# Cross-attention of head pair 0 placed between token tiles of the second query projection, in a one-core encoder layer

### What does this kernel compute?

```python
def cross_attend(h, mem_k, mem_v, w_cq, g_cq, w_co):
    b, t, _ = h.shape
    q = rmsnorm((h @ w_cq).reshape(b, t, X_HEADS, X_HEAD_DIM), g_cq)      # 4 heads of 256
    s = jnp.einsum('bqhd,bkhd->bhqk', q, mem_k.astype(q.dtype)).astype(jnp.float32) * (X_HEAD_DIM ** -0.5)
    p = jax.nn.softmax(s, axis=-1).astype(q.dtype)
    o = jnp.einsum('bhqk,bkhd->bqhd', p, mem_v.astype(q.dtype)).reshape(b, t, X_WIDTH)
    return o @ w_co

def layer_tail(x, mem_k, mem_v, g_cross, w_cq, g_cq, w_co, g_ffn, w_pq, sub_keys1, sub_keys2, expert_u, expert_v):
    x = x + cross_attend(rmsnorm(x, g_cross), mem_k, mem_v, w_cq, g_cq, w_co)
    return x + peer_ffn(rmsnorm(x, g_ffn), w_pq, sub_keys1, sub_keys2, expert_u, expert_v)
```

### What was edited?

The prompt's units of head pair 0 no longer wait for the second query projection: in loop steps 0 to 4 TensorE projects tile m of unit 13, transposes that tile's queries of head pair 0, computes the scores of unit m, and then the probabilities and values of earlier units. Transposes of head pair 1 and of the sample tile stand in steps 4 to 6, the pad of `QX` before the first sample unit (step 6). The attention units have a new order: p00 p01 p02 p03 p10 p11 s0 p12 s1 p13 s2 ... s7 (before: p00 p10 s0 ... s7 and six prompt units). ScalarE and VectorE do the norm of unit 13 tile by tile in the same steps. The first half of the transposed queries moves to where `v_tm` was. The first three tiles of output projection unit 14 stand in the loop's last three steps.

```diff
-        cqT = at(QK, KT, T)
+        cqT = (at(V5, KT // 2, T), at(QK, KT // 2, T))
...
-        XU = spread([("p", hp, qt) for qt in range(PT_TILES) for hp in range(2)])
+        XU = [("p", 0, qt) for qt in range(PT_TILES)] + [("p", 1, 0), ("p", 1, 1), ("s", 0, 0), ("p", 1, 2), ("s", 1, 0),
+                                                         ("p", 1, 3)] + [("s", b, 0) for b in range(2, DEC_B)]
+        QTURNS = {m: [(m, 0)] for m in range(PT_TILES)}
+        QTURNS |= {4: [(0, 1), (1, 1)], 5: [(2, 1), (3, 1)], 6: [(NT - 1, 0), (NT - 1, 1)]}
... TensorE
-            for t in range(NT):
-                project(13, hT, "cq", t)
-            for t in range(NT):
-                pe.wait_ge(hn["cq"][3], NT + t + 1)
-                for g in range(2):
-                    ps, done = open_group(pe, ("cqT", t, g))
...
+            def turn_queries(t, g):
+                pe.wait_ge(hn["cq"][3], NT * g + t + 1)
+                ps, done = open_group(pe, ("cqT", t, g))
...
+            def project_crossed(t):
+                for m, (kind, a, qt) in enumerate(XU):
+                    if (qt == t and kind == "p") or (kind == "s" and t == NT - 1):
+                        drained(pe, "xo", m)
+                project(14, hT, "co", t)
+
+            for m in range(len(XU) + 4):
+                if m < NT:
+                    project(13, hT, "cq", m)
+                for t, g in QTURNS.get(m, ()):
+                    turn_queries(t, g)
                 if m < len(XU):
                     x_scores(m)
                 if 2 <= m < len(XU) + 2:
                     x_probs(m - 2)
-                if m >= 3:
+                if 3 <= m < len(XU) + 3:
                     x_values(m - 3)
                 if m >= 4 and XU[m - 4][0] == "s":
                     x_turn(m - 4)
-            for t in range(NT):
...
-                project(14, hT, "co", t)
+                if m > len(XU):
+                    project_crossed(m - len(XU) - 1)
+            for t in range(3, NT):
+                project_crossed(t)
... ScalarE
+            def query_square(i):
+                u, t = 12 + i // NT, i % NT
+                dst = cq_tm[:, t, (u - 12) * 512:(u - 11) * 512]
                 ahead(u, t)
                 full(act, "w", 11, NT - 1)
...
+                copy_out(dst, "cq", u, t, scale=1.0 / USCALE)
+                drained(act, "cq", u, t)
+                if i >= 2:
+                    act.wait_ge(hn["cq"][1], i - 1)
+                act.activation(sq[:, i % 2, :], dst, ACT.Square).then_inc(hn["cq"][0], 1)
+
+            def query_root(i):
+                act.wait_ge(hn["cq"][1], i + 1)
+                act.activation(hn_rs[:, i % 2, 0:2], hn_ss[:, i % 2, 0:2], ACT.Sqrt, scale=1.0 / 256, bias=eps_sb)\
+                   .then_inc(hn["cq"][2], 1)
+
+            for i in range(NT + 1):
+                if i < NT:
+                    query_square(i)
+                if i:
+                    query_root(i - 1)
+            act.wait_ge(outs["v"], 16)
...
-            for m in range(len(XU) + 2):
+            for m in range(len(XU) + 3):
+                if m < NT:
+                    query_square(NT + m)
+                    query_root(NT + m)
+                for t, g in QTURNS.get(m, ()):
+                    if g == 1:
+                        full(act, "cq", 13, NT - 1)
+                    copy_out(cqT[g][:, :, t * P:(t + 1) * P], "cqT", t, g)
                 if m < len(XU):
                     x_exp(m)
... VectorE (query_sum and query_norm hold head_norm's instructions for one tile)
+            def pad_queries():
+                for g in range(2):
+                    drained(dve, "cqT", NT - 1, g)
+                link(dve, dve.memset(QX, 0.0), dve_step)
+                for g in range(2):
+                    ins = dve.tensor_copy(QX[:, 4 * g:4 * g + 4, :, 0:DEC_T],
+                                          cqT[g][:, :, SEQ:T].rearrange("p c (b t) -> p c b t", b=DEC_B))
+                    if g == 0:
+                        link(dve, ins, dve_step)
+                ins.then_inc(qx_s, 1)
...
             for m in range(len(XU) + 3):
+                if m < NT:
+                    query_sum(NT + m)
+                    query_norm(NT + m)
+                if m == max(QTURNS):
+                    pad_queries()
                 if m < len(XU):
                     x_max(m)
```

More of the change, by code:

```diff
@@ L326, in peer_stream_step @@
         SMU = spread([("p", h, qt) for qt in range(PT_TILES) for h in range(AH)])
-        XU = spread([("p", hp, qt) for qt in range(PT_TILES) for hp in range(2)])
+        XU = [("p", 0, qt) for qt in range(PT_TILES)] + [("p", 1, 0), ("p", 1, 1), ("s", 0, 0), ("p", 1, 2), ("s", 1, 0),
+                                                         ("p", 1, 3)] + [("s", b, 0) for b in range(2, DEC_B)]
+        QTURNS = {m: [(m, 0)] for m in range(PT_TILES)}
+        QTURNS |= {4: [(0, 1), (1, 1)], 5: [(2, 1), (3, 1)], 6: [(NT - 1, 0), (NT - 1, 1)]}
+        assert XU.index(("s", 0, 0)) == max(QTURNS)
         def values_key(unit, name, m):
@@ L611, in _ @@
                 project_normed(12, hT, "cq", "cross", t)
-            for t in range(NT):
-                project(13, hT, "cq", t)
-            for t in range(NT):
-                pe.wait_ge(hn["cq"][3], NT + t + 1)
-                for g in range(2):
-                    ps, done = open_group(pe, ("cqT", t, g))
[L618 to L621, removed]
+            def turn_queries(t, g):
+                pe.wait_ge(hn["cq"][3], NT * g + t + 1)
+                ps, done = open_group(pe, ("cqT", t, g))
+                for j in range(4):
+                    mm = pe.transpose(ps[:, j * P:(j + 1) * P], cq_tm[:, t, (4 * g + j) * P:(4 * g + j + 1) * P],
+                                      ident)
+                mm.then_inc(done, 1)
             def x_scores(m):
@@ L633, in x_scores @@
                         for d in range(2):
-                            mm = pe.matmul(ps[:, i * NMEM:(i + 1) * NMEM], cqT[:, 4 * a + 2 * i + d, qt * P:(qt + 1) * P],
+                            mm = pe.matmul(ps[:, i * NMEM:(i + 1) * NMEM], cqT[a][:, 2 * i + d, qt * P:(qt + 1) * P],
                                            mkT[:, 4 * a + 2 * i + d, :], start=(d == 0), stop=(d == 1))
@@ L684, in x_turn @@
                 mm.then_inc(done, 1)
-            for m in range(len(XU) + 3):
+            def project_crossed(t):
[8 more added lines that the diff above has]
+                    turn_queries(t, g)
                 if m < len(XU):
@@ L694, in _ @@
                     x_turn(m - 4)
-            for t in range(NT):
-                for m, (kind, a, qt) in enumerate(XU):
-                    if (qt == t and kind == "p") or (kind == "s" and t == NT - 1):
-                        drained(pe, "xo", m)
-                project(14, hT, "co", t)
+                if m > len(XU):
+                    project_crossed(m - len(XU) - 1)
+            for t in range(3, NT):
+                project_crossed(t)
             project_then_norm(15, hT, "co", "ffn")
@@ L1200, in _ @@
             norm_stats("cross", lambda t: act.wait_ge(x_mix, NT + t + 1))
-            def cq_free(u, t):
+            def query_square(i):
+                u, t = 12 + i // NT, i % NT
+                dst = cq_tm[:, t, (u - 12) * 512:(u - 11) * 512]
                 ahead(u, t)
                 full(act, "w", 11, NT - 1)
[L1204 to L1208, removed]
+                copy_out(dst, "cq", u, t, scale=1.0 / USCALE)
[13 more added lines that the diff above has]
+            act.wait_ge(outs["v"], 16)
             def x_exp(m):
@@ L1222, in x_exp @@
                 ins.then_inc(free, 1)
-            for m in range(len(XU) + 2):
+            for m in range(len(XU) + 3):
[6 more added lines that the diff above has]
+                    copy_out(cqT[g][:, :, t * P:(t + 1) * P], "cqT", t, g)
                 if m < len(XU):
                     x_exp(m)
-                if m >= 2:
+                if 2 <= m < len(XU) + 2:
                     if m >= SM + 2:
@@ L1570, in _, with query_sum, query_norm @@
             residual("w", 10, x_mix, "cross")
[L1571 to L1577, removed]
+            def query_sum(i):
+                dve.wait_ge(hn["cq"][0], i + 1)
+                dve.tensor_reduce(hn_ss[:, i % 2, 0:2], sq[:, i % 2, :].rearrange("p (h d) -> p h d", h=2), AX.X, ALU.add)\
+                   .then_inc(hn["cq"][1], 1)
+            def query_norm(i):
+                u, t = 12 + i // NT, i % NT
+                v = cq_tm[:, t, (u - 12) * 512:(u - 11) * 512].rearrange("p (h d) -> p h d", h=2)
+                root = hn_rs[:, i % 2, 0:2]
+                dve.wait_ge(hn["cq"][2], i + 1)
+                link(dve, dve.reciprocal(root, root), dve_step)
+                link(dve, dve.tensor_tensor(v, v, root.unsqueeze(2).to_broadcast([P, 2, 256]), ALU.mult), dve_step)
+                dve.tensor_tensor(v, v, gcq.unsqueeze(1).to_broadcast([P, 2, 256]), ALU.mult)\
+                   .then_inc(hn["cq"][3], 1)
```

(8 more changed lines are left out.)

### What did one profiled run look like?

How to read it: one execution, slowest core, us unless ns; L and a number is a source line. 1 busy time by engine, 2 the same in 40 slices (tenths; PEclk the granted TensorE clock), 3 DMA queues, 4 the chain that set the end, 5 groups by cost and what they waited for, 6 DMA issues and landing times.

```text
span 2487.1 us, 36434 instructions
## 1 busy us (share of the span) xinstructions
PE 2321.9 (93%) x14820; PEld 1400.0 (56%) x14820; DVE 1394.4 (56%) x2531; ACT 1049.9 (42%) x1352; POOL 824.6 (33%) x509
## 2 busy tenths in 40 slices
PE   6996777899898979999999999999999999999999
PEld 3443453544646757777777777777744444444444
DVE  5235256836545996657768555020037777777773
ACT  5444623435332234446565656454322333333332
POOL 2423203132032123332323232233345665566400
PEclk9997766999999989999999999999999999999999
DMA  4322307432522014345556565734477888888853
GB/s 162 112 101 85 102 20 262 167 135 69 203 70 92 11 64 138 127 136 169 188 165 192 160 196 168 268 131 137 145 272 296 328 301 300 308 338 338 338 228 136
DMA packets 200551, 445.06 MB, mean 179 GB/s; under 512 B 18417, under 2 KB 83970, under 8 KB 192194
## 3 DMA queue, kind: packets, MB, share of 16 engines
q1 hardware_dynamic: 168562, 326.26, 38.0%
q0 software_dynamic: 31824, 116.48, 12.7%
HBM read 358.40 MB, written 84.02 MB: 178 GB/s over the span
## 4 chain that ended last, share of the span: by engine, by line
PE 61%; DMA 16%; DVE 12%; ACT 5%; issue 3%; SPq 2%; POOL 1%; DVEq 0%; ACTq 0%
PE banks L742 29%; PE banks L376 14%; DMA arena<-g_dram 10%; PE banks L782 8%; DMA arena<-u_t 4%; PE banks L716 2%; DVE arena L1753 2%; DVE arena L1735 1%; ACT arena L1269 1%; DVE arena L1739 1%; PE banks L763 1%; SPq L838 1%; DVE arena L1742 1%; ACT arena L1072 1%; DMA arena<-mv_c 1%
## 5 line engine op out<-in xcount | busy, mean ns | idle before, releaser
L742 PE MATMUL banks<-arena 128*128 128x320 f16 x6144 | 843.6, 300 | 13.7 <-issue 13.7
L742 PEld LDWEIGHTS banks<-arena 128*128 128x128 f16 x6144 | 601.0, 98 | 246.6 <-issue 14.1
L782 PE MATMUL banks<-arena 128*128 128x512 f16 x3072 | 664.1, 379 | 5.3 <-DVE arena L1742 4.5
L996 POOL TENSOR_TENSOR arena<-arena 128x1024 f16<-128x1024 f32 x128 | 287.4, 2247 | 673.5 <-ACT arena L1261 673.5
L782 PEld LDWEIGHTS banks<-arena 128*128 128x128 f16 x3072 | 300.1, 98 | 369.1 <-DVE arena L1742 6.9
L376 PE MATMUL banks<-arena 128*128 128x512 f16 x1632 | 367.1, 388 | 18.6 <-POOL arena L892 11.8
L892 POOL TENSOR_TENSOR arena<-arena 128x2048 f16<-128x2048 f32 x40 | 163.0, 4081 | 391.6 <-ACT arena L1029 391.3
L376 PEld LDWEIGHTS banks<-arena 128*128 128x128 f16 x1632 | 162.1, 100 | 219.3 <-issue 24.2
L1735 DVE TENSOR_TENSOR arena<-arena 128x512 f32<-128x512 f32 x128 | 87.8, 686 | 342.0 <-DMA arena<-g_dram 341.8
L1277 ACT ACTIVATE arena<-arena 128x1024 f16<-128x1024 f32 x128 | 134.7, 1053 | 308.4 <-DMA arena<-v_t 225.2
L1252 ACT ACTIVATE arena<-banks 128x640 f32<-128x640 f32 x128 | 90.3, 705 | 330.9 <-PE banks L742 330.8
(11 more groups left out here) (217 smaller groups left out, 2095.8 us busy)
## 6 DMA issues: line engine op xcount, KB each, us to landing
arena<-u_t SPq DMA_DIRECT2D x128, 512.0 KB, 3.8
arena<-v_t SPq DMA_DIRECT2D x128, 512.0 KB, 8.4
g_dram<-arena SPq DMA_DIRECT2D x128, 320.0 KB, 2.4
w_dram<-arena SPq DMA_DIRECT2D x16, 2048.0 KB, 10.0
arena<-w_dram SPq DMA_DIRECT2D x32, 1024.0 KB, 5.1
arena<-g_dram SPq DMA_DIRECT2D x128, 256.0 KB, 9.5
arena<-w_in SPq DMA_DIRECT2D x12, 1024.0 KB, 5.1
arena<-bias_p POOLq DMA_DIRECT2D x32, 256.0 KB, 3.1
```

Source lines behind the costliest of these rows:

```text
L742: mm = pe.matmul(PS[:, 2 * (n % 2) + i, 0:320], u16[:, n % RING, a, kk, :], b[:, kk, 320 * i:320 * i + 320], start=(kk == 0 and x == 0), s ...
L782: mm = pe.matmul(PS[:, g, :], a16[:, m % YRING, a, t * P:(t + 1) * P], v16[:, m % YRING, b, half * 512:(half + 1) * 512], start=(m == 0 an ...
L996: pool.tensor_tensor(u16[:, n % RING, 1, :, :].rearrange("p k e -> p (k e)"), ust[:, n % RING, :, :].rearrange("p k e -> p (k e)"), u16[:, ...
```

### How long did it take before?

| | |
|---|---|
| time, median of 3 runs | 2488.24 us (2485.5 to 2492.74) |
| profiled execution | 2488.88 us |
| its span | 2487.1 us |
| TensorE (PE) busy | 2321.9 us, 93% |
| VectorE (DVE) busy | 1394.4 us, 56% |
| ScalarE (ACT) busy | 1049.9 us, 42% |
| GpSimd (POOL) busy | 824.6 us, 33% |
| mean granted TensorE clock | 0.964 of full |
| chain that ended last | PE 61%, DMA 16%, DVE 12%, ACT 5% |

### What happened to the run time?

New time over old: 1.0112, so slower.

| | median, us | runs | ratio to the kernel before, 95% interval |
|---|---|---|---|
| before | 2488.47 | 4 (2485.5 to 2492.74) | |
| after | 2517.78 | 4 (2516.6 to 2518.76) | 1.0112 (1.0093 to 1.0130) |

The change made the kernel slower by 1.1%, 29 us. The profiled execution of the changed kernel has a span of 2514.8 us, 27.7 us more than before.

What follows compares the result with a forecast made beforehand. TensorE's in-order program was taken as the bound, with 12.9 us idle where the change acts. Idle time of about 31 us instead meant 18 us slower; with 2 us for the clock, 2508 us, range 2494 to 2525.

Steps and rivals of the forecast that it cites:

- the clock: In the stretch of the second query projection, short stops may lower TensorE's granted clock among the projections too; 2 us added.
- The stops in five steps: Loop steps 0 to 4, ahead of prompt scores: TensorE idles 3.6 us each; 20 us with weight splits.
- The chain: ScalarE's copy through square, sum, root to first turned-query copy 2.3 us, that copy 0.5, table load 1.28: 4.1 us.
- The 1.9 us for weight splits in the first two steps: Over the first two loop steps, where ScalarE also splits weights, TensorE idles 1.9 us more.
- The pad before the first sample unit: Clearing the padded queries, 1.78 us, now follows two fresh copies; TensorE idles about 3.5 us.
- The loads of memory keys and values: Six sample units in a row, each needing loads that took 8.5 us; TensorE's waits stay near 7 us.
- The idle sum: TensorE's idle time where the change acts: about 31 us against 12.9, so 18 us slower.
- The way to the other side: ScalarE's function stays loaded, stops are 2.2 us, DMA waits end; 15 us replace 12.9, better packing brings 2485 us; faster 0.06.

### Why was the prediction right, and which term was too small?

**The forecast.** It said slower by 20 us, 2508 us with a range of 2494 to 2525. The kernel took 2517.78 us against 2488.47, a ratio of 1.0112 (1.0093 to 1.0130). The direction was right, and so was the mechanism of the stops; one term, the clock, was much too small, and the stops came out somewhat shorter than forecast, which hid a small part of it. Idle time was to grow by 18 us and grew by 16.6; slower matmuls were to cost 2 us and cost 11.9.

**The main cause.** TensorE has to wait, between the token tiles of the second query projection, for queries that ScalarE hands out only after the norm of the projection just done, and such a stop is mostly paid twice: once as idle time and once as matmuls at a low granted clock behind it. The five stops are 16.6 us long, with some 7.3 us of slower matmuls behind them. Between equal points of the two programs the stretch grew by 28.5 us, 16.6 us of them more idle time and 11.9 us slower matmuls of the same number; what the five stops do not account for came with a later pad of the samples' queries and with a new order of the attention units. With the queries turned one step ahead, and the interleave kept, the stretch gave back 12.1 us (7.0 idle, 5.1 slower matmuls) and the ratio fell from 1.0112 to 1.0057 (1.0039 to 1.0076). The converse also holds: four such stops put into the kernel before, with no attention unit moved, gave a ratio of 1.0121 (1.0087 to 1.0156), and their 18.8 us of idle time brought 8.4 us of slow matmuls with them.

**Step by step:**

- *The stops in five steps, forecast 3.6 us each and 20 us in all.* Measured 3.31, 4.30, 3.15, 3.15 and 2.72 us, 16.6 in all. The chain was as forecast: copy 0.58, square 0.63, table load 1.28, root 0.29, copy. The first stop has no table load; from the second on it stands there because roots and exponentials now alternate. The forecast added its full 1.28 us to each stop, but VectorE sums the squares at the same time, 0.69 us, for which ScalarE would wait anyway: with four stops and no table load in the kernel before, square to root took 1.38 us, and here 1.94 us, so a load adds 0.56 us. The 1.9 us for weight splits in the first two steps held: ScalarE's chain began 0.78 and 1.16 us later than in the third.
- *The pad before the first sample unit, forecast 3.5 us.* Measured 4.04 us. With the queries turned one step ahead, clearing earlier brought it to 2.35 us and the stretch shrank by 3.7 us; the rest of the stop is other work that VectorE does first.
- *The loads of memory keys and values, forecast near 7 us as before.* Measured 8.8 us, against 7.3 us before. The new order of units alone, in the kernel before, cost a ratio of 1.0028 (1.0011 to 1.0045) and 5.5 us of the stretch: 2.4 idle, 3.0 slower matmuls. The forecast had put the new order at nothing.
- *The idle sum, forecast 31 us against 12.9.* Measured 29.5 us: 3.4 us less in the stops, 0.5 more in the pad and 1.8 more behind the loads.
- *The clock, forecast 2 us.* This is the term that failed: it was 11.9 us. The mean granted clock of the stretch fell from 0.98 to 0.91. The forecast did say that the clock may fall among the projections with the short stops, but it gave no working for its 2 us and left it out of the price of a stop. The trace of the kernel before has such a price: the first two sample score groups stand on both sides of a 3.1 us wait, and 16 such matmuls took 1.09 us ahead of it and 1.96 us behind it. The timeline of the kernel before had this:

```profile
618.96 1.09 PE L641 MATMUL banks<-arena 128*32 128x256 f32 x16 [0.70 <-issue]
623.17 0.97 PE L651 MATMUL banks<-arena 128*128 128x128 f32 x4 [3.12 <-DVE arena L1596]
624.07 1.96 PE L641 MATMUL banks<-arena 128*32 128x256 f32 x16
```

- *The way to the other side* (table loads and DMA waits vanish, 2485 us) did not happen, and its own sum, 15 us of idle time for 12.9, gives no gain. Even with the turns one step ahead and the earlier pad the kernel stayed slower, at 1.0037 (1.0020 to 1.0055): the idle time that the interleave could hide was 5 us, and the new order of the units costs as much.
- *The output projection's tiles in the loop's end.* The forecast gave them no term, and the changed kernel with them put back behind the loop had a ratio of 1.0104 (1.0072 to 1.0137), not to be told from 1.0112. In the traces, one of each, the stretch with them was 2.5 us shorter.

**The account of the stretch's 28.5 us,** as differences of single profiles: 12.1 us went with the turns one step ahead, 3.7 with the earlier pad, 3.1 with other work put into the wait ahead of the scores of step 4, and 5.5 belong to the order of the units. 4.1 us are left, and with them stops of 1.6 to 2.6 us that no run took away. The timed runs bear out the first of these steps. The last two they do not resolve: the ratios were 1.0057, 1.0037 and 1.0049, each within some 0.002.

**The clock behind a stop.** A stop of 4.11 us was followed by 24 matmuls in 7.04 us, against 5.34 us for 24 without a stop before them: part of them ran at the lower of the two levels, 1.2 instead of 2.4 GHz. The Trainium skill, "TensorE: Matmul & The Clock Gate", section "HAM oscillation — how this bites in real kernels", tells of a loop where every wait lowers the clock again, so that the warm-up is paid once per step; the trace agrees in four stops of four with nothing else moved, and in four of the five ahead of scores (behind the 2.72 us stop, the shortest, eight score matmuls took 3.55 us against 1.89). The third of these, 3.15 us long, was followed by scores in 1.97 us and a projection in 5.34 us, at full clock, so a stop of this length need not lower it.

**The table loads.** ScalarE's root and exponential alternate in steps 0 to 4, and each change of function showed a load of 1.28 us, nine in the changed kernel where the kernel before had one. The Trainium skill, "ScalarE: Activation LUTs", section "Table sets: the hidden batching unit", says to do all calls of one set together. The trace agrees in direction: from the second stop on each has such a load in it, which lengthened it by 0.56 us as worked out above. The same page's section "What ACT_TABLE_LOAD costs" gives 1283 ns for the load, as measured, and about 1380 ns more for a drain. The second part is not seen here: the square of 0.63 us began at 600.20 us, the load at 600.85, the root at 602.14. The measurement decides.

### What carries over to other kernels?

Before work of one chain is laid between tiles of another, ask whether the first thing it does needs what another engine makes of the tile just finished; if so, produce that one step earlier, or the in-order engine stops in every step, where a block-wise order stops once. Price a stop of some 3 to 6 us on TensorE at its length plus a little under half of it again for slower matmuls behind it (8.4 us on 18.8 us, and 7.3 on 16.6 us, here). Before a table load is added to a chain, look whether another engine works at the same time. And an idle sum read from the profile is the most that filling it can win: here 5 us that the interleave could reach stood against five new stops. Whether the copies of the turned queries could stand ahead of the norm on ScalarE, with TensorE's order kept, was not tried.

### What was not expected of the hardware?

- The clock behind stops: 24 projection matmuls took 6.64 to 8.08 us behind stops of 4.1 to 6.4 us, and 5.34 us without. Stops of 1.57 to 1.77 us with the queries turned ahead were followed by full speed (scores in 1.97 us, a projection in 5.34 us). One stop of 1.57 us was not: in the kernel that also had other work put into the wait of step 4, the values behind it took 3.45 us, against 2.05 us behind the same stop with the turns ahead alone.
- One stop of 3.15 us cost no clock and an equally long one did (scores 1.97 against 2.61 us). What tells them apart was not tried.
